# A hybrid encoder layer on one core: forward differences and mask of the chunk scan also by matmuls, one of four decayed C products on VectorE, summing up and gating set apart

## The chip, the cores and the metric

The kernel runs on one core of a Trainium2 chip. The metric is device time in microseconds (us), the median of several executions. Before the change the three shown gave a median of 1964.64 us, the lowest 1960.99 and the highest 1967.15.

Engines: TensorE (PE, with its weight loads PEld), VectorE (DVE), ScalarE (ACT), GpSimd (POOL), SyncE (SP, which only issues DMAs here). Each works through its own queue of instructions in order; semaphores tie them together.

## The reference, cut to what matters

A layer has an input projection, differential attention, a bidirectional state-space scan, an output projection and a mixture of 16 experts, for two sequences: a sample of 1024 tokens (8 chunks of 128) and a prompt of 512 (4 chunks). The change lies in the last part of the scan. With cs the running sum of a = dt * a_neg within a chunk, for each head and each direction:

```python
a_cs = jnp.cumsum(a, axis=-1)
lmat = segsum_exp(a)                       # exp(cs[l] - cs[s]) where s <= l, else 0
cb = jnp.einsum('bclgn,bcsgn->bcgls', cc, bc)
y_diag = jnp.einsum('bcgls,bcgrls,bcsgrp->bclgrp', cb, lmat, xf)
y_off = jnp.einsum('bclgn,bcgrpn,bcgrl->bclgrp', cc, prev, jnp.exp(a_cs))
return y_diag + y_off
```

The forward and the backward result are summed, the skip term xs * d_skip is added, and the sum is multiplied by silu(z) ("gated"). There are 8 heads in two groups of four that share B and C.

## The kernel before, in words

**Units.** After attention, the kernel builds the states of all chunks, and then makes the outputs in units. A unit is one chunk, one group of four heads, one direction: 4 units a chunk, 32 for the first sequence and 16 for the second. Unit number n4 has chunk step cc = n4 // 4 (the chunks are taken from the last to the first), group (n4 // 2) % 2, and direction n4 % 2 (even is forward, odd backward). For every unit there are these steps:

1. TensorE, `rows_of` (L2200): one matmul, 128 x 512, spreads the running sums over all partitions of a PSUM bank, `row_bank(n)`; four banks in turn.
2. ScalarE, `row_exp` (L1037): er = exp of that bank.
3. GpSimd (L681): cr = er * C, the decayed C product, into one of four buffers.
4. The decay matrix dl. Odd (backward) units: TensorE, `diff_of`, adds two matmuls into the same bank, minus the running sums of the rows (L2243) and the mask (L2245, identity times `neg_r`), and ScalarE takes one exp of 512 columns (L1081). Even (forward) units: VectorE, `masked`, adds the mask while it copies the bank to dl (L1644), and ScalarE takes four exps of 128 columns with a bias for each head (L1086).
5. VectorE (L1678): mr = dl * CB. CB comes from four matmuls a chunk, `cb_of` (L2254).
6. TensorE: four matmuls with mr (L2287) and four with cr (L2290) add the unit's output to the chunk's bank. The forward state of the first chunk and the backward state of the last one are zero, so that the two units concerned in each of those chunks have only the four matmuls with mr.

After the last unit of a chunk VectorE's `combined` adds the skip term in four instructions (L1654) and multiplies by the gate (L1658). GpSimd also scans the backward states between chunks (L687, L692). ScalarE makes the high part (L1076) and VectorE and GpSimd the low part (L1663, L666) of four slices of the attention output in between.

**Order.** All order is written out by hand. TensorE, for each n4: `rows_of(n4 + 4)`, on n4 % 4 == 1 `cb_of` of the next chunk, `diff_of(n4 + 2)` (on odd n4 only), then it waits for mr and cr and issues the unit. ScalarE: `row_exp(n4 + 2)`, then dl of n4. VectorE: `masked(n4 + 2)`, mr of n4, and on n4 % 4 == 0 `combined` of the chunk before. GpSimd: four cr of the chunk, then the state scan. `rows_of(n4 + 4)` may overwrite its bank once the unit n4 has left it: for odd units when dl is done (`l_done`), for even ones when `masked` is (`d_done`). dl and mr have three buffers each. mr of n4 waits until the unit n4 - 3 is done on TensorE; TensorE waits on `z_used` before it starts the bank of the chunk two back. After the last unit of a sequence `combined` ends the stage; squares on ScalarE (L1098) and more follow.

Of the kernel before, what the change touches and what calls it, by code (L numbers as in the profile page):

```python
# [19 lines left out]
P = 128  # L20
# [57 lines left out]
def hybrid_encoder(nc, x, w_in, w_out, w_moe, params, consts, rope, gains, y):  # L78
# [4 lines left out]
    def at(name, kb, shape, dt=F32):  # L83
        return nc.alloc_sbuf_tensor_at(name, shape, dt, offset=base + int(kb * KB) // 32 * 32)

    def sem(name):
        return ctx.enter_context(nc.semaphore(name))

    with ctx:
# [41 lines left out]


        ident_r = at("ident_r", S0 + 12, [P, P], F32R)
        neg_r = at("neg_r", S0 + 12.5, [P, P], F32R)
        csT = at("csT", S0 + 13, [P, 2, P], F32R)
        csX = at("csX", S0 + 8, [P, 2, 512], F32R)
        a_dir = at("a_dir", S0 + 14, [P, 2, P])
# [135 lines left out]
        xt_done, bt_done, xf_done, bt_out, xs_done = (sem("xt_done"), sem("bt_done"), sem("xf_done"), sem("bt_out"),  # L273
                                                      sem("xs_done"))
        st_done, st_out, scan_b_done = sem("st_done"), sem("st_out"), sem("scan_b_done")
        cb_done, row_done, e_done, d_done, l_done = (sem("cb_done"), sem("row_done"), sem("e_done"),
                                                     sem("d_done"), sem("l_done"))
        m_done, c_done, yh_done = sem("m_done"), sem("c_done"), sem("yh_done")
        a_split, csT_done, diff_done = sem("a_split"), sem("csT_done"), sem("diff_done")
        z_in = [sem("z_in0"), sem("z_in1")]  # L280
# [88 lines left out]
        def row_bank(n):  # L369

            return pb[(6, 7, 2, 3)[n % 4]]

        LATE = NE - 2

# [189 lines left out]
        def _(pool):  # L564
# [10 lines left out]
            for s, (t0, nt, blocks, cap) in enumerate(SEQS):  # L575
# [66 lines left out]
                        a_dir[:, d, 0:16 * nt].rearrange("p (t n) -> p t n", n=16)[:, :, 8 * d:8 * d + 8],  # L642
                        dts[:, 6, 0:16 * nt].rearrange("p (t n) -> p t n", n=16)[:, :, 8 * d:8 * d + 8]))
                own.step(pool.tensor_copy(ident_r[:, :], ident))
                own.step(pool.tensor_copy(neg_r[:, :], c("neg_b")))
                own.wait()
                pool.memset(mark[0:1, 7:8], 0.0).then_inc(a_split, 1)

# [20 lines left out]
                for cc in range(nt):  # L669
                    k = 8 * s + cc  # L670
                    ch = nt - 1 - cc
                    if cc == nt // 2 + 1 - s:
                        if s == 0:
                            pool.wait_ge(yh_done, 16)
                        att_lo_p(1)
                    for u in range(4):
                        g, d, n = u // 2, u % 2, 4 * k + u
                        pool.wait_ge(e_done, n + 1)
                        if cc:
                            pool.wait_ge(yh_done, n - 3)  # L680
                        pool.tensor_tensor(  # L681
                            cr[s][:, n % 4, :].rearrange("p (h l) -> p h l", h=4),
                            er[s][:, n % 4, :].rearrange("p (h l) -> p h l", h=4),
                            xbc[:, 6 + g, 2 + ch * P:2 + ch * P + P].unsqueeze(1).to_broadcast([P, 4, P]),
                            ALU.mult).then_inc(c_done, 1)
                    if 1 <= ch - 1 <= nt - 2:
                        own.link(pool.tensor_tensor(  # L687
                            scan_t[:, :].rearrange("p (h q) -> p h q", h=SH),
                            state[1][:, ch - 1, :].rearrange("p (h q) -> p h q", h=SH),
                            dts[:, 8, (ch - 1) * 16 + 8:(ch - 1) * 16 + 16].unsqueeze(2).to_broadcast([P, SH, 64]),  # L690
                            ALU.mult))
                        pool.tensor_tensor(state[1][:, ch - 2, :], state[1][:, ch - 2, :], scan_t[:, :],  # L692
                                           ALU.add).then_inc(scan_b_done, 1)
                        pool.wait_ge(scan_b_done, 6 * s + cc + 1)
# [118 lines left out]
        def _(act):  # L813
# [63 lines left out]
            for s, (t0, nt, blocks, cap) in enumerate(SEQS):  # L877
# [154 lines left out]
                def row_exp(n4):  # L1032
                    n = 32 * s + n4
                    act.wait_ge(row_done, n + 1)
                    if n4 >= 4:
                        act.wait_ge(c_done, n - 3)
                    act.activation(er[s][:, n % 4, :], row_bank(n), ACT.Exp).then_inc(e_done, 1)  # L1037

                turned_b(0)
# [27 lines left out]
                for n4 in range(4 * nt):  # L1067
                    n = 32 * s + n4
                    cc, g, d = n4 // 4, (n4 // 2) % 2, n4 % 2
                    if n4 + 2 < 4 * nt:  # L1070
                        row_exp(n4 + 2)
                    for k in range(4):
                        if n4 == (3 * k + 2 if s else 4 * k + 8):
                            if s == 0:
                                act.wait_ge(yh_done, 4 * (k + 1))
                            act.activation(mix_hi[:, mix_at[k], 0:L], qT[:, k, 0:L], ACT.Copy).then_inc(mix_hi_done, 1)  # L1076
                    if d:
                        act.wait_ge(diff_done, n // 2 + 1)
                        if n4 >= 3:
                            act.wait_ge(m_done, n - 2)  # L1080
                        ins = act.activation(dl[:, n % 3, :], row_bank(n), ACT.Exp)  # L1081
                    else:
                        act.wait_ge(d_done, n // 2 + 1)
                        for hh in range(4):
                            col = (nt - 1 - cc) * 16 + 4 * g + hh
                            ins = act.activation(dl[:, n % 3, hh * P:(hh + 1) * P], dl[:, n % 3, hh * P:(hh + 1) * P],  # L1086
                                                 ACT.Exp, bias=dts[:, 7, col:col + 1])
                    ins.then_inc(l_done, 1)
                end()


# [176 lines left out]
        def _(dve):  # L1268
# [88 lines left out]
            for s, (t0, nt, blocks, cap) in enumerate(SEQS):  # L1357
# [276 lines left out]
                end()  # L1634


                def masked(n4):
                    n = 32 * s + n4
                    if n4 % 2:
                        return  # L1640
                    dve.wait_ge(e_done, n + 1)
                    if n4 >= 3:
                        dve.wait_ge(m_done, n - 2)
                    tt(dl[:, n % 3, :].rearrange("p (h l) -> p h l", h=4),  # L1644
                       row_bank(n).rearrange("p (h l) -> p h l", h=4),
                       c("neg_f").unsqueeze(1).to_broadcast([P, 4, P]), ALU.add).then_inc(d_done, 1)

                def combined(cc):

                    k = 8 * s + cc  # L1650
                    tk = slice(2 + (nt - 1 - cc) * P, 2 + (nt - cc) * P)
                    dve.wait_ge(yh_done, 4 * k + 4)
                    for jj in range(4):
                        own.step(stt(out=xbc[:, jj, tk], in0=xbc[:, jj, tk], scalar=p_("d_skip", jj),  # L1654
                                     in1=pb[4 + cc % 2][:, jj * P:(jj + 1) * P], op0=ALU.mult, op1=ALU.add))
                    own.wait()
# [9 lines left out]
                masked(0)  # L1666
                masked(1)
                for n4 in range(4 * nt):
                    n = 32 * s + n4
                    cc, g, d = n4 // 4, (n4 // 2) % 2, n4 % 2  # L1670
                    k = 8 * s + cc
                    if n4 + 2 < 4 * nt:
                        masked(n4 + 2)
                    dve.wait_ge(l_done, n + 1)
                    dve.wait_ge(cb_done, k + 1)
                    if n4 >= 3:
# [2 lines left out]
                       dl[:, n % 3, :].rearrange("p (h l) -> p h l", h=4),  # L1679
                       pb[cc % 2][:, g * P:(g + 1) * P].unsqueeze(1).to_broadcast([P, 4, P]), ALU.mult  # L1680
                       ).then_inc(m_done, 1)
                    if n4 % 4 == 0 and n4:
                        combined(cc - 1)
                    if n4 in ((10, 26), (6, 10))[s]:
                        k = 2 * ((10, 26), (6, 10))[s].index(n4)
                        dve.wait_ge(yh_done, 4 * t0 + n4 - 2)
# [2 lines left out]

                nh = L // BLK  # L1690

                combined(nt - 1)
                end()
                phase(dve, ph + 4, phase_dve)
                for k in range(4, KT):
# [299 lines left out]
        def _(pe):  # L1995
# [37 lines left out]
            for s, (t0, nt, blocks, cap) in enumerate(SEQS):  # L2033
# [158 lines left out]
                def rows_of(n4):  # L2192

                    n = 32 * s + n4
                    if n4 >= 4 and n4 % 2:
                        pe.wait_ge(l_done, n - 3)
                    elif n4 >= 4:
                        pe.wait_ge(d_done, n // 2 - 1)
                    i, b, u = csT_place(nt, n4)
                    mm(row_bank(n), unit_row[:, 8 * b + u:8 * b + u + 1].to_broadcast([P, P]), csX[:, i, :],  # L2200
                       start=True, stop=True).then_inc(row_done, 1)
# [32 lines left out]
                def diff_of(n4):  # L2234

                    n = 32 * s + n4
                    if n4 % 2 == 0 or n4 >= 4 * nt:
                        return
                    pe.wait_ge(e_done, n + 1)
                    i, b, u = csT_place(nt, n4)  # L2240
# [4 lines left out]
                    mm(out, ident_r[:, :], neg_r[:, :].unsqueeze(1).to_broadcast([P, 4, P]), start=False, stop=True,  # L2245
                       skip_group_check=True).then_inc(diff_done, 1)

                def cb_of(cc):
# [11 lines left out]
                rows_of(2)  # L2260
                rows_of(3)
                cb_of(0)
                diff_of(1)
                for n4 in range(4 * nt):
                    n = 32 * s + n4
# [8 lines left out]
                        cb_of(cc + 1)  # L2274
                    diff_of(n4 + 2)
                    pe.wait_ge(m_done, n + 1)
                    pe.wait_ge(c_done, n + 1)
                    if n4 == 0:
                        pe.wait_ge(st_out, 2 * (8 * s + nt))
                    if d == 1 and ch <= nt - 3:  # L2280
# [274 lines left out]
```

## Time and profile before

| what | value |
|---|---|
| median of 3 runs | 1964.64 us (1960.99 to 1967.15) |
| span of the profiled execution | 1964.9 us, 0.26 us over the median |
| PE busy | 1847.5 us, 94% |
| DVE busy | 1462.8 us, 74% |
| ACT busy | 1062.9 us, 54% |
| POOL busy | 315.1 us, 16% |
| units of the first sequence on TensorE, first to last | 503.90 to 562.25 us |
| units of the second sequence | 920.41 to 946.75 us |

No time outside the span is given for the profiled execution; the span stands for its time. In the tables of instructions a row is one instruction or a run of like ones. The end of a matmul is modelled, so starts are the safer numbers: from one `rows_of` (L2200) to the next is one turn of TensorE's loop. Most of the 1965 us is the expert stage; the scan's units take 84.7 us of it.

### The profile page before, as it was taken

What the parts mean: (1) busy time and instruction counts of PE and PEld (TensorE: products, weight loads), DVE (VectorE), ACT (ScalarE), POOL (GpSimd) and SP (SyncE); (2) the same over time, 40 slices, a digit from 0 to 9 for tenths busy, and PEclk for the clock granted to TensorE, in tenths of its full rate; (3) what the DMA queues carried; (4) which work ended last, traced back from release to release, by engine and by line L of the source; (5) the groups of instructions that cost most, each with busy time, mean ns of one, the idle gap of its engine ahead of it and who ended that gap; (6) DMA issues with size and microseconds to landing.
All of it is one profiled execution on the core that took longest, in us unless ns stands there. A gap on an engine that the chain in (4) does not pass through costs nothing.

```text
span 1964.9 us, 31666 instructions
## 1 busy us (share of the span) xinstructions
PE 1847.5 (94%) x11554; PEld 1651.2 (84%) x11554; DVE 1462.8 (74%) x2272; ACT 1062.9 (54%) x1536; POOL 315.1 (16%) x334
## 2 busy tenths in 40 slices
PE   6999998998999999978969999999999999999995
PEld 6888876887679978756868999999999999999994
DVE  4445777998876578887677777778877777878786
ACT  4324337896751432386435665555556555565574
POOL 1000002221940100034210111001121111011110
PEclk9999999999999999988978999999999999999998
DMA  5333230000131523200346777777777777777886
GB/s 208 102 104 134 80 117 11 1 1 1 33 147 69 215 76 97 97 12 17 124 183 225 251 257 240 230 259 247 254 267 259 244 234 242 259 258 246 304 277 237
DMA packets 62755, 325.13 MB, mean 165 GB/s; under 512 B 8336, under 2 KB 14608, under 8 KB 32464
## 3 DMA queue, kind: packets, MB, share of 16 engines
q1 hardware_dynamic: 46640, 265.55, 38.0%
q0 software_dynamic: 16032, 58.47, 10.2%
q8 instruction: 53, 0.87, 0.2%
q14 instruction: 30, 0.25, 0.0%
HBM read 287.55 MB, written 34.87 MB: 164 GB/s over the span
## 4 chain that ended last, share of the span: by engine, by line
PE 80%; DVE 10%; ACT 5%; issue 3%; DMA 1%; POOL 1%; SPq 0%; POOLq 0%; DVEq 0%; ACTq 0%
PE psum L2437 20%; PE psum L2001 10%; PE psum L2003 10%; PE psum L2002 10%; PE psum L2438 9%; PE psum L2460 3%; PE psum L2459 3%; PE psum L2152 3%; PE psum L2131 2%; PE psum L2140 1%; PE psum L2132 1%; DVE wlo L1275 1%; DVE conv_acc L1436 1%; ACT prob L980 1%; PE psum L2229 1%
## 5 line engine op out<-in xcount | busy, mean ns | idle before, releaser
L2437 PE MATMUL psum<-xT,whi 128*128 128x384 f32 x1024 | 295.3, 360 | 1.2 <-DVE xT L1977 1.2
L2437 PE MATMUL psum<-xT,whi_x 128*128 128x384 f32 x1024 | 293.7, 359 | 0.0
L1906 DVE TENSOR_TENSOR wlo_x<-wraw_x,whi_x 128x2048 fp32r<-128x2048 f32 x96 | 218.4, 2287 | 59.1 <-ACT whi_x L1213 59.1
L2438 PE MATMUL psum<-xT,wlo 128*128 128x192 f32 x1024 | 257.1, 251 | 0.0
L2438 PE MATMUL psum<-xT,wlo_x 128*128 128x192 f32 x1024 | 256.4, 250 | 0.0
L2001 PE MATMUL psum<-ht_hi,whi 128*128 128x512 f32 (+1 forms) x624 | 238.6, 382 | 12.2 <-DVE ht_lo L1297 6.8
L2002 PE MATMUL psum<-ht_lo,whi 128*128 128x512 f32 (+1 forms) x624 | 235.5, 377 | 0.0
L2003 PE MATMUL psum<-ht_hi,wlo 128*128 128x512 f32 (+1 forms) x624 | 235.3, 377 | 0.0
L1906 DVE TENSOR_TENSOR wlo<-wraw,whi 128x2048 fp32r<-128x2048 f32 x94 | 213.5, 2283 | 16.2 <-ACT whi L1213 16.2
L2438 PEld LDWEIGHTS psum<-xT,wlo 128*128 128x128 f32 x1024 | 196.7, 192 | 0.6
L2438 PEld LDWEIGHTS psum<-xT,wlo_x 128*128 128x128 f32 x1024 | 195.6, 191 | 0.0
L2437 PEld LDWEIGHTS psum<-xT,whi 128*128 128x128 f32 x1024 | 193.3, 189 | 2.2 <-issue 1.6
L2437 PEld LDWEIGHTS psum<-xT,whi_x 128*128 128x128 f32 x1024 | 192.2, 188 | 0.0
L1213 ACT ACTIVATE whi_x<-wraw_x 128x2048 fp32r<-128x2048 f32 x96 | 179.9, 1906 | 1.1 <-DMA wraw_x<-moe_chunks 1.0
L1213 ACT ACTIVATE whi<-wraw 128x2048 fp32r<-128x2048 f32 x94 | 177.7, 1909 | 1.7 <-DMA wraw<-moe_chunks 1.7
L2001 PEld LDWEIGHTS psum<-ht_hi,whi 128*128 128x128 f32 x624 | 120.0, 192 | 35.9 <-DVE wlo L1275 7.8
L2003 PEld LDWEIGHTS psum<-ht_hi,wlo 128*128 128x128 f32 x624 | 120.0, 192 | 21.1
L2002 PEld LDWEIGHTS psum<-ht_lo,whi 128*128 128x128 f32 x624 | 120.3, 193 | 20.1
L1275 DVE TENSOR_TENSOR wlo<-wraw,whi 128x2048 fp32r<-128x2048 f32 x46 | 105.2, 2287 | 40.3 <-ACT whi L822 40.1
L1225 ACT ACTIVATE hid<-hm 128x192 fp32r<-128x192 f32 x128 | 40.5, 364 | 167.4 <-DVE hm L1921 167.4
L822 ACT ACTIVATE whi<-wraw 128x2048 fp32r<-128x2048 f32 x46 | 87.8, 1909 | 62.4 <-PE psum L2003 62.4
L2001 PE MATMUL psum<-whi,mix_hi 128*128 128x256 f32 x384 | 110.9, 289 | 4.0 <-DVE x L1722 2.3
(378 smaller groups left out, 4109.1 us busy)
## 6 DMA issues: line engine op xcount, KB each, us to landing
wraw<-moe_chunks SPq DMA_DIRECT2D x96, 1024.0 KB, 5.9
wraw_x<-moe_chunks SPq DMA_DIRECT2D x96, 1024.0 KB, 6.3
wraw<-w_in_chunks SPq DMA_DIRECT2D x36, 1024.0 KB, 4.9
wraw<-w_out_chunks SPq DMA_DIRECT2D x8, 1024.0 KB, 5.5
xin<-x POOLq DMA_DIRECT2D x12, 512.0 KB, 5.7
acc_scratch<-x POOLq DMA_DIRECT2D x12, 512.0 KB, 3.3
h_scratch<-h POOLq DMA_DIRECT2D x12, 512.0 KB, 4.1
fin<-acc_scratch SPq DMA_DIRECT2D x11, 512.0 KB, 10.9
```

What stands on the lines that cost most here:

```text
L822: act.activation(whi[:, g % 2, :, :], wraw[:, g % 2, :].rearrange("p (k n) -> p k n", k=KT), ACT.Copy).then_inc(w_hi_done, 1)
L1213: act.activation(moe_hi[i % 4], moe_raw[i % 4].rearrange("p (k n) -> p k n", k=KT), ACT.Copy).then_inc(w_hi_done, 1)
L1275: tt(wlo[:, g % 2, :, :], wraw[:, g % 2, :].rearrange("p (k n) -> p k n", k=KT), whi[:, g % 2, :, :].bitcast(F32), ALU.subtract).then_inc( ...
L1906: tt(moe_lo[i % 4], moe_raw[i % 4].rearrange("p (k n) -> p k n", k=KT), moe_hi[i % 4].bitcast(F32), ALU.subtract).then_inc(w_lo_done, 1)
L2001: mm(out, wh, xh, start=first, stop=False, **kw)
L2002: mm(out, wh, xl, start=False, stop=False, **kw)
L2003: return mm(out, wl, xh, start=False, stop=final, **kw)
L2152: last = mm(pb[6 + (w // 4) % 2][:, (w % 4) * P:(w % 4 + 1) * P], wgtT[:, w % 2, kk * P:(kk + 1) * P], v[:, kk, h * P:(h + 1) * P], start= ...
L2437: mm(bank[:, 0:2 * TOK], hi[:, k, cols], xT[:, k, :], start=(k == 0), stop=False)
L2438: last = mm(bank[:, 0:TOK], lo[:, k, cols], xT[:, k, 0:TOK], start=False, stop=(k == KT - 1))
L2459: mm(bank_p, hid[:, k, P:256], hi[:, :, k, :], start=(k == 0), stop=False)
L2460: last = mm(bank_p, hid[:, k, P:256], lo[:, :, k, :], start=False, stop=(k == KT - 1))
```

## The change

Even units get their decay matrix in the way of the odd ones: `diff_of` now runs for every unit, with the mask of its direction (`neg_r[0]` forward, `neg_r[1]` backward; the forward mask is one more copy, made by GpSimd before the scan), and ScalarE takes one exp of 512 columns. `masked` and the four exps with a bias go. The fourth decayed C product of a chunk (group 1, backward) is made by VectorE in `last_c`, after mr of the second unit; it has its own semaphore `c_last`. `combined` is cut in two: `summed_up` stays after mr of the first unit of the next chunk, `gated` comes after mr of its third unit. All rows now wait for `l_done`.

```diff
-                    for u in range(4):
+                    for u in range(3):                      # GpSimd: cr
                         g, d, n = u // 2, u % 2, 4 * k + u
...
-                    if n4 >= 4:
-                        act.wait_ge(c_done, n - 3)
+                    if n4 >= 4:
+                        c_made(act, n - 4)
...
-                    if d:
-                        act.wait_ge(diff_done, n // 2 + 1)
-                        ...
-                    else:
-                        act.wait_ge(d_done, n // 2 + 1)
-                        for hh in range(4):
-                            ins = act.activation(dl[:, n % 3, hh * P:(hh + 1) * P], ..., ACT.Exp, bias=...)
+                    act.wait_ge(diff_done, n + 1)
+                    if n4 >= 3:
+                        act.wait_ge(m_done, n - 2)
+                    act.activation(dl[:, n % 3, :], row_bank(n), ACT.Exp).then_inc(l_done, 1)
...
-                def masked(n4):
...
+                def last_c(cc):
+                    n = 4 * (8 * s + cc) + 3
+                    tk = slice(2 + (nt - 1 - cc) * P, 2 + (nt - cc) * P)
                     dve.wait_ge(e_done, n + 1)
+                    if cc:
+                        dve.wait_ge(yh_done, n - 3)
+                    tt(cr[s][:, 3, :].rearrange("p (h l) -> p h l", h=4),
+                       er[s][:, 3, :].rearrange("p (h l) -> p h l", h=4),
+                       xbc[:, 7, tk].unsqueeze(1).to_broadcast([P, 4, P]), ALU.mult).then_inc(c_last, 1)
...
-                    if n4 % 4 == 0 and n4:
-                        combined(cc - 1)
+                    if n4 % 4 == 0 and cc:
+                        summed_up(cc - 1)
+                    if n4 % 4 == 1:
+                        last_c(cc)
+                    if n4 % 4 == 2 and cc:
+                        gated(cc - 1)
...
-                    if n4 >= 4 and n4 % 2:                  # rows_of
-                        pe.wait_ge(l_done, n - 3)
-                    elif n4 >= 4:
-                        pe.wait_ge(d_done, n // 2 - 1)
+                    if n4 >= 4:
+                        pe.wait_ge(l_done, n - 3)
...
-                    if n4 % 2 == 0 or n4 >= 4 * nt:         # diff_of
+                    if n4 >= 4 * nt:
                         return
...
+                diff_of(0)
                 diff_of(1)
...
-                    pe.wait_ge(c_done, n + 1)
+                    c_made(pe, n)
```

## Rows read from the trace of the kernel before

**Rows 1.** The page: busy time by engine, and the chain that ended last.

```profile
PE 1847.5 (94%) x11554; PEld 1651.2 (84%) x11554; DVE 1462.8 (74%) x2272; ACT 1062.9 (54%) x1536; POOL 315.1 (16%) x334
PE 80%; DVE 10%; ACT 5%; issue 3%; DMA 1%; POOL 1%; SPq 0%; POOLq 0%; DVEq 0%; ACTq 0%
```

**Rows 2.** Windows: length, busy PE, PEld, DVE, ACT, POOL, then clock, DMA.

```profile
503.90:562.25 58.35, 54.18 (x566) 39.67 (x566) 46.80 (x82) 45.73 (x111) 51.69 (x44) 1.00 0.16 51
920.40:946.75 26.35, 24.32 (x262) 18.09 (x262) 20.97 (x38) 21.85 (x55) 22.24 (x20) 1.00 0.21 72
546.40:554.80 8.40, 8.40 (x90) 6.23 (x91) 6.95 (x13) 6.13 (x16) 6.82 (x7) 1.00 0.28 81
```

**Rows 3.** The chain, last chunk of the first sequence: start us, us, what.

```profile
557.27 0.04 DVE xbc L1654
...
558.43 0.06 DVE xbc L1658
...
559.04 0.69 DVE mr L1678
559.78 0.45 PE psum L2287 x4
...
562.27 0.04 DVE xbc L1654
...
563.43 1.84 DVE xbc L1658
```

**Rows 4.** TensorE's timeline, steady units: start us, us of the instruction.

```profile
546.38 0.49 PE L2200 MATMUL psum<-csX,unit_row 128*128 128x512 f32 x1
...
547.88 0.49 PE L2200 MATMUL psum<-csX,unit_row 128*128 128x512 f32 x1
...
549.82 0.49 PE L2200 MATMUL psum<-csX,unit_row 128*128 128x512 f32 x1
550.24 0.45 PE L2287 MATMUL psum<-mr,xf 128*64 128x128 f32 x4
...
551.32 0.50 PE L2200 MATMUL psum<-csX,unit_row 128*128 128x512 f32 x1
...
553.71 0.49 PE L2200 MATMUL psum<-csX,unit_row 128*128 128x512 f32 x1
```

**Rows 5.** Groups by line in 503.90 to 562.25: busy, mean ns, idle before.

```profile
L681 POOL TENSOR_TENSOR cr<-er,xbc 128x512 f32<-128x512 f32 x30 | 34.2, 1167 | 2.4 <-PE psum L2290 2.0
L1678 DVE TENSOR_TENSOR mr<-dl,psum 128x512 f32<-128x512 f32 x31 | 20.6, 681 | 6.5 <-ACT dl L1086 5.6 <-ACT dl L1081 0.9
L1081 ACT ACTIVATE dl<-psum 128x512 f32<-128x512 f32 x16 | 9.5, 591 | 1.4 <-PE psum L2245 1.3
L1663 DVE TENSOR_TENSOR mix_lo<-qT,mix_hi 128x1024 fp32r<-128x1024 f32 x2 | 2.7, 1326 | 0.0
```

**Rows 6.** TensorE's timeline, second sequence's start: start us, us, idle before.

```profile
918.24 0.40 PE L2245 MATMUL psum<-neg_r,ident_r 128*128 128x512 f32 x1
...
920.41 0.45 PE L2287 MATMUL psum<-mr,xf 128*64 128x128 f32 x4 [1.55 <-DVE mr L1678]
...
922.81 0.66 PE L2287 MATMUL psum<-mr,xf 128*64 128x128 f32 x8
923.39 0.50 PE L2200 MATMUL psum<-csX,unit_row 128*128 128x512 f32 x1
```

**Rows 7.** ScalarE's timeline, one forward unit's four exps.

```profile
547.40 1.27 ACT L1086 ACTIVATE dl<-dl,dts 128x128 f32<-128x128 f32 x4
```

**Rows 8.** TensorE's timeline, a wait within the first sequence.

```profile
545.30 0.45 PE L2287 MATMUL psum<-mr,xf 128*64 128x128 f32 x4 [0.77 <-DVE mr L1678]
```

**Rows 9.** One line in the whole run: duration ns min/median/max; first, last start.

```profile
L1658 DVE TENSOR_TENSOR xbc<-xbc,zin x12: 693/1036/1844, 511.1 to 947.9; 128x512 f32<-128x512 f32 x12
```

**Rows 10.** TensorE idle before the 48 L2200, by what ended it: us, times.

```profile
  issue: 6.5, 38
```

**Rows 11.** SyncE's timeline: the load behind the z loads, and the next.

```profile
552.37 29.83 SPq L465 DMA_DIRECT2D wraw<-w_out_chunks  x2
```

More of the change, by code:

```diff
@@ L133, in hybrid_encoder @@
         ident_r = at("ident_r", S0 + 12, [P, P], F32R)
-        neg_r = at("neg_r", S0 + 12.5, [P, P], F32R)
+        neg_r = [at("neg_f_r", S0 + 6, [P, P], F32R), at("neg_b_r", S0 + 12.5, [P, P], F32R)]
         csT = at("csT", S0 + 13, [P, 2, P], F32R)
@@ L275, in hybrid_encoder @@
         st_done, st_out, scan_b_done = sem("st_done"), sem("st_out"), sem("scan_b_done")
-        cb_done, row_done, e_done, d_done, l_done = (sem("cb_done"), sem("row_done"), sem("e_done"),
-                                                     sem("d_done"), sem("l_done"))
+        cb_done, row_done, e_done, l_done = sem("cb_done"), sem("row_done"), sem("e_done"), sem("l_done")
+        c_last = sem("c_last")
         m_done, c_done, yh_done = sem("m_done"), sem("c_done"), sem("yh_done")
@@ L371, in row_bank, with c_made @@
             return pb[(6, 7, 2, 3)[n % 4]]
+        def c_made(eng, n):
+            if n % 4 == 3:
+                eng.wait_ge(c_last, n // 4 + 1)
+            else:
+                eng.wait_ge(c_done, 3 * (n // 4) + n % 4 + 1)
         LATE = NE - 2
@@ L644, in _ @@
                 own.step(pool.tensor_copy(ident_r[:, :], ident))
-                own.step(pool.tensor_copy(neg_r[:, :], c("neg_b")))
+                own.step(pool.tensor_copy(neg_r[0][:, :], c("neg_f")))
+                own.step(pool.tensor_copy(neg_r[1][:, :], c("neg_b")))
                 own.wait()
@@ L1076, in _ @@
                             act.activation(mix_hi[:, mix_at[k], 0:L], qT[:, k, 0:L], ACT.Copy).then_inc(mix_hi_done, 1)
-                    if d:
-                        act.wait_ge(diff_done, n // 2 + 1)
-                        if n4 >= 3:
-                            act.wait_ge(m_done, n - 2)
-                        ins = act.activation(dl[:, n % 3, :], row_bank(n), ACT.Exp)
-                    else:
-                        act.wait_ge(d_done, n // 2 + 1)
-                        for hh in range(4):
[L1085 to L1088, printed above, removed]
+                    act.wait_ge(diff_done, n + 1)
+                    if n4 >= 3:
+                        act.wait_ge(m_done, n - 2)
+                    act.activation(dl[:, n % 3, :], row_bank(n), ACT.Exp).then_inc(l_done, 1)
                 end()
@@ L1634, in _, with summed_up @@
                 end()
-                def masked(n4):
-                    n = 32 * s + n4
-                    if n4 % 2:
-                        return
+                def last_c(cc):
+                    n = 4 * (8 * s + cc) + 3
+                    tk = slice(2 + (nt - 1 - cc) * P, 2 + (nt - cc) * P)
                     dve.wait_ge(e_done, n + 1)
[L1642 to L1648, printed above, removed]
+                    if cc:
[3 more added lines that the diff above has]
+                       xbc[:, 7, tk].unsqueeze(1).to_broadcast([P, 4, P]), ALU.mult).then_inc(c_last, 1)
+                def summed_up(cc):
                     k = 8 * s + cc
@@ L1655, in combined, with gated @@
                                      in1=pb[4 + cc % 2][:, jj * P:(jj + 1) * P], op0=ALU.mult, op1=ALU.add))
+                def gated(cc):
+                    k = 8 * s + cc
+                    tk = slice(2 + (nt - 1 - cc) * P, 2 + (nt - cc) * P)
                     own.wait()
@@ L1664, in att_lo @@
                        ).then_inc(mix_lo_v, 1)
-                masked(0)
-                masked(1)
                 for n4 in range(4 * nt):
@@ L1671, in _ @@
                     k = 8 * s + cc
-                    if n4 + 2 < 4 * nt:
-                        masked(n4 + 2)
                     dve.wait_ge(l_done, n + 1)
@@ L1690, in _ @@
                 nh = L // BLK
-                combined(nt - 1)
+                summed_up(nt - 1)
+                gated(nt - 1)
                 end()
@@ L2244, in diff_of @@
                        start=False, stop=False, skip_group_check=True)
-                    mm(out, ident_r[:, :], neg_r[:, :].unsqueeze(1).to_broadcast([P, 4, P]), start=False, stop=True,
+                    mm(out, ident_r[:, :], neg_r[n4 % 2][:, :].unsqueeze(1).to_broadcast([P, 4, P]), start=False, stop=True,
                        skip_group_check=True).then_inc(diff_done, 1)
```

## The prediction, made before the change was run

> **What bounds the kernel now.** I read the page first. TensorE is busy 94% of the span and carries 80% of the chain that ended last [rows 1], but that is mostly the expert stage, which the change does not touch. So I looked for the stretches in which the changed lines run: from the first unit's matmuls to the last unit's, 503.90 to 562.25 us for the first sequence and 920.40 to 946.75 for the second, 58.35 + 26.35 = 84.7 us [rows 2]. Only these can move. The chain in order of time then shows that they lie on the path: it goes through TensorE's units, ends with `combined` on VectorE, and the stage behind begins only when its multiplication has ended [rows 3].
>
> Within the stretches no engine is alone in front: TensorE 54.2 us busy of 58.35, GpSimd 51.7, VectorE 46.8, ScalarE 45.7 [rows 2]. The question is which of them is late where. From 546.4 to 554.8 TensorE is busy all of 8.40 us [rows 2], and its timeline gives the price of each part of its loop by the distance from one `rows_of` to the next [rows 4]: 1.50 us (546.38 to 547.88) for rows and a full unit; 1.94 (547.88 to 549.82) with a pair of `diff_of` matmuls, so a pair costs 0.44; 2.39 (551.32 to 553.71) with a pair and `cb_of`, so that costs 0.45. Rows alone are 0.42 (549.82 to 550.24), a full unit 1.08. A unit without state takes 0.58 (922.81 to 923.39) [rows 6], 0.50 less.
>
> With these I sum TensorE's own work between first and last unit. A chunk without pairs is 4 x 1.50 + 0.45 = 6.45. First sequence: 8 x 6.45 = 51.6, and 15 pairs, 6.6, is 58.2; less five rows outside the stretch (one ahead of the first unit, four that the end does not need) 2.1, one `cb_of` 0.45, four short units 2.0: 53.7. The stretch is 58.35, so 4.7 us are gaps. Second sequence: 25.8 + 7 pairs 3.1 - 4.5 = 24.4, gaps 2.0. The gaps are waits for mr: in a chunk's second unit, where mr stands behind the whole of `combined` (0.77 us at 545.30 [rows 8], smaller ones in other chunks), and in the last chunk, where the unit at 559.78 waits for the mr of 559.04, behind `combined` from 557.27 on [rows 3]. The relief that the change gives to ScalarE, VectorE and GpSimd is worth at most these 6.7 us and the start. What it adds is put on TensorE.
>
> **The change part by part.**
>
> *TensorE.* Each of the 24 forward units gets a pair. Two pairs a sequence stand ahead of the first unit: `diff_of(0)`, and `diff_of(2)`, in the first turn of the loop. Between first and last unit 14 are added in the first sequence and 6 in the second: 20 x 0.44 = 8.8 us. The operands have the shape of the present pairs, so 0.44 should hold; 0.39 (one of the two alone, as modelled in 918.24 [rows 6]) and 0.50 are bounds (7.8 to 10 us). Can such a pair lie beside other work? Only in a gap, and the gaps shrink below. Above the stated 0.44 the bounds are kept for the range. TensorE's work becomes 53.7 + 6.2 = 59.9 and 24.4 + 2.6 = 27.0 us.
>
> *Start.* Before, the first unit came after mask on VectorE, four exps, and mr: in the second sequence from 918.64 (918.24 + 0.40), the end of the backward pair, to 920.41 [rows 6]. Now `diff_of(0)` takes the place of `diff_of(1)` and ends at 918.64; exp 0.04 + 0.59 [rows 5], to 919.27; then TensorE may do rows 4 (they wait now for `l_done`, not for the mask) and the pair of unit 2, 0.86, to 920.13; mr (0.68 [rows 5]) is there at 920.0. The first unit starts at 920.15, 0.26 earlier. The same for the first sequence: -0.5 in all. The units start together with a work list that is longer by nothing else.
>
> *ScalarE.* Four exps in 1.27 us [rows 7] become one of 0.59 [rows 5]: 24 x 0.68 = 16 us less, 45.7 to about 35 us in the first stretch. Off the path, so worth only what gaps it closes. In a turn of 1.94 us ScalarE has about 1.2 us of work; where a high part is put in, some 1.0 us (an estimate, 1024 columns against the 512 of 0.59), dl is ready some 2.6 us after the turn two back began, and needed at 3.9. The new waits (`diff_of` for `e_done`, `rows_of` for `l_done`) ask for results about one turn old. I take 0 for them. Nearest row for a wait that always costs: 0.17 us ahead of each `rows_of` (6.5 us in 38) [rows 10]; upper bound 20 x 0.17 = 3.4 us. Below zero is excluded, a wait gives nothing back.
>
> *VectorE.* Masks go, one product a chunk comes. From the end E of a chunk's last unit its queue is now: `summed_up` 1.16 (557.27 to 558.43 [rows 3]), mr 0.68, `last_c`, mr, `gated`, mr. The second unit's mr is ready at E + 1.9; TensorE asks for it at E + 1.94 + 0.42 + 0.45 + 0.44 = 3.25. So the gaps at second units close. The fourth unit's mr is ready at E + 3.2 + `last_c` + `gated`, asked for at 1.94 + 2.39 + 1.94 + 0.86 = 7.1. The product on VectorE is in no row; `gated`'s multiplication (two SBUF operands, same shape) is the nearest: 0.69 to 1.84 us, median 1.04 [rows 9]. I take 1.04 for each: ready at E + 5.3, with the 1.33 us low part [rows 5] that two chunks of a sequence have, 6.6. No gap. Both at 1.84: 6.9, and 8.2 with the low part: 1.1 us late in two chunks, some 0.4 in the two of the second sequence, whose low part is half as long: 3.0 us at most.
>
> *GpSimd.* Three products a chunk at 1.17 [rows 5] and the state scan, some 6.1 us of a chunk's 8.2, against 7.3 before. It makes cr up to four units ahead, so its own low part, one in each sequence during the scan, is hidden too. The extra mask copy lies ahead of the state scan, where it waits for ScalarE anyway. `gated` frees the z buffer later, so SP's z loads and the w_out load behind them, issued at 552.37 [rows 11], shift by some 4 us; the first use is behind the stage's end at 565.3 [rows 3]. Nothing for either.
>
> *End.* Once rows are no longer needed TensorE's turns are short and VectorE is late. From E = 557.27: mr of unit 29 no longer stands behind the gate, so its unit starts at E + 1.9 and not + 2.5. But now `last_c` and `gated` stand ahead of the mr of the last two units: unit 30 at E + 3.1, gate to 3.7, mr to 4.3, last unit 4.35 to 5.4. That was 5.0 before (557.27 to 562.27 [rows 3]). TensorE's work in it is two pairs, two full and two short units, 4.2: a gap of 1.2 a sequence stays. The end of `summed_up` and `gated` of the last chunk is as before.
>
> *Sum.* Added pairs +8.8; gaps 4.7 to 1.2 and 2.0 to 1.2, together -4.3; start -0.5: +4.0 us. The profiled execution's span is 1964.9, so 1968.9; the median shown lies 0.26 below it, so **1968.6 us**.
>
> **The rivals.**
>
> *A, the forecast:* TensorE sets the pace, 1968.6 by the sum, 1966.5 to 1971 with its small bounds.
>
> *B, the wait costs too:* TensorE pays 0.17 us with each added pair, +3.4: 1972.0. It ends on the slower side as soon as a pair costs over 0.54 us (0.44 and the 1.9 us that are left to 0.3%, over 20). For it: such a piece stands ahead of most rows [rows 10]. Against it: the present pairs have a wait as well, and 1.94 - 1.50 holds it already [rows 4].
>
> *C, VectorE late at fourth units:* `last_c` and `gated` both near 1.84, +3.0: 1971.6. It decides when the two take over 3.9 us together, 2.6 in chunks with the low part. The long durations of `gated` stand where GpSimd works too. The Trainium skill (SBUF — State Buffer, section "SBUF: two separate sides") says that a VectorE operation with two SBUF inputs and a GpSimd operation exclude each other for a whole instruction; the change makes one more such pair a chunk. As an estimate by that rule, a product meets at worst one of GpSimd's 1.1 us and its own 0.69, about 1.8; the trace's 1.84 agrees.
>
> *D, the pairs fall into gaps:* if TensorE only seemed full and VectorE and ScalarE set its pace, the pairs cost nothing and the gaps shrink as above: -4.3 - 0.5, 1959.8. For it: mr waits 6.5 us in all, mostly for exps [rows 5], and three engines are each over 75% busy [rows 2]. Against: 8.40 of 8.40 us [rows 2], and the even distances of rows 4.
>
> **How the numbers follow.** A 0.68, B 0.12, C 0.10, D 0.08, else 0.02. What a measurement of this kernel tells from no change is about 0.3%, 5.9 us. A is +4.0 with some 2 us of spread in the medians, so about one in six of it ends over +5.9; B mostly does, C half: slower 0.28. Faster needs D and luck: 0.04. The same: 0.68. Range 1962.5 to 1975.0: it leaves out D, and holds B and C with both bounds nearly added (4.0 + 3.4 + 3.0).
>
> **What the profile after would show.** Distances between `rows_of` of 1.94, 1.94, 1.94, 2.39 us in nearly all chunks, and windows where TensorE is full; the exps of dl 48 times 0.59; the stretches about 60.9 and 28.2 us long; no wait for mr at second units, one of about a microsecond in the last chunk. Distances over 2.0 without a wait on another engine would speak for B, a fourth unit that waits for mr for C. Distances of 1.5 with pairs in them would prove me wrong.

## The result, and the profile after

The changed kernel took 1971.44 us (median of 8 runs, 1967.74 to 1976.37) against 1962.11 us of the kernel before (8 runs): ratio 1.0051, 95% interval 1.0038 to 1.0064. Measured once more, beside the experiments, it was 1967.86 against 1961.68, ratio 1.0036 (1.0022 to 1.0049). So the change makes the kernel slower by some 6 to 9 us. The profiled execution has a span of 1974.4 us; the time reported for it is 1976.37.

The two stretches of units, windows as in [rows 2] (length; busy PE, PEld, DVE, ACT, POOL; clock, DMA), for the kernel after:

```profile
504.16:565.38 61.22, 60.62 (x595) 43.82 (x594) 42.58 (x76) 37.34 (x66) 43.45 (x37) 1.00 0.16 50
923.73:952.01 28.28, 27.68 (x275) 19.83 (x274) 20.36 (x36) 17.92 (x34) 18.37 (x17) 1.00 0.21 70
546.40:554.80 8.40, 8.40 (x82) 6.01 (x81) 5.76 (x13) 4.62 (x9) 4.08 (x4) 1.00 0.11 31
```

They grew from 58.35 to 61.22 us and from 26.35 to 28.28: 2.9 and 1.9, 4.8 us together. TensorE is busy all but 0.6 us of each, by the modelled ends. All other engines have less to do: ScalarE 37.3 where it had 45.7, GpSimd 43.5 where it had 51.7. The growth of 4.8 us is less than the 8.8 of 20 added pairs at 0.44 each: some 4 us of TensorE's gaps closed beside them.

TensorE's timeline, the answer to [rows 4]: the starts of `rows_of`, now L2204.

```profile
547.84 0.49 PE L2204 MATMUL psum<-csX,unit_row 128*128 128x512 f32 x1
548.17 0.38 PE L2247 MATMUL psum<-minus_row,csT 128*128 128x512 f32 x1
548.39 0.40 PE L2249 MATMUL psum<-neg_f_r,ident_r 128*128 128x512 f32 x1
...
549.79 0.49 PE L2204 MATMUL psum<-csX,unit_row 128*128 128x512 f32 x1
...
551.73 0.49 PE L2204 MATMUL psum<-csX,unit_row 128*128 128x512 f32 x1
...
553.67 0.50 PE L2204 MATMUL psum<-csX,unit_row 128*128 128x512 f32 x1
```

Each turn takes 1.94 or 1.95 us, forward units too, where they took 1.50. Turns with `cb_of` too are even now, 2.39 or 2.40 us throughout the first sequence; in the kernel before the same timeline has four of them at 2.89 to 3.23 us, which are the gaps at second units. The end of the first sequence in the chain, as [rows 3]:

```profile
560.06 0.07 DVE xbc L1654
...
561.69 0.69 DVE cr L1644
562.38 0.60 DVE mr L1679
562.98 0.60 DVE xbc L1663
563.58 0.61 DVE mr L1679
564.19 0.04 issue
564.23 0.45 PE psum L2292 x4
```

From the end of the last full chunk, 560.03, to the last unit's end, 565.38, are 5.35 us, against 5.0 before: the C product (L1644) and the gate (L1663) now stand ahead of the mr that the last units wait for. At the second sequence's start TensorE's timeline reads:

```profile
921.78 0.39 PE L2249 MATMUL psum<-neg_f_r,ident_r 128*128 128x512 f32 x1
...
923.73 0.45 PE L2292 MATMUL psum<-mr,xf 128*64 128x128 f32 x4
```

From the pair's end (921.78 + 0.39 = 922.17) to the first unit are 1.56 us, 1.77 before [rows 6].

The scan explains 4.8 us less 0.4 at its starts. The two profiled executions differ by 1974.4 - 1964.9 = 9.5 us. Cut at the same points of the work, the difference is 0.3 us ahead of the first stretch, 2.9 in it, 0.2 between the two, 1.9 in the second, 0.9 from there to the last 32 router matmuls of the second sequence, 3.1 in these matmuls, and 0.2 in all that follows. So 4.0 us lie at the router, far behind the scan, in code that the change does not touch. TensorE's timeline, before (L2379), then after (L2384):

```profile
1008.14 3.70 PE L2379 MATMUL psum<-par,h2T 128*128 128x16 f32 x32
```

```profile
1014.27 6.85 PE L2384 MATMUL psum<-par,h2T 128*128 128x16 f32 x32
```

And the windows of the kernel after around it (length, TensorE busy, granted clock, DMA):

```profile
1007.70:1011.50 3.80, 3.80 (x37) 1.00 0.83 338
1011.50:1014.20 2.70, 2.70 (x15) 0.52 0.96 387
1014.20:1021.20 7.00, 6.92 (x34) 0.50 0.26 104
```

The granted clock fell from 1.00 to 0.50 (2.4 to 1.2 GHz) at about 1011.6 us, 2.7 us ahead of these matmuls, while TensorE was busy and the DMAs were at work. In the kernel before it fell at about the same time, 1011.6, but there the last router matmuls ended at 1011.84. At the lower clock they took 6.85 us and not 3.70. The clock stays low to 1052.5 us (to 1042.3 before), but behind the router matmuls the two executions differ by those 0.2 us only. Whether the change brought this about, or chance, the experiments had to tell.

### The profile page after: what moved, and what is told of

Read it like the earlier page. It is cut to its first block, busy times and chain, and to the rows that moved or that the text cites. A ratio compares the mean times of both kernels' runs of the same rounds, so it can differ in the third digit from the quotient of the medians.

```text
span 1974.4 us, 31670 instructions
## 1 busy us (share of the span) xinstructions
PE 1867.2 (95%) x11602; PEld 1666.2 (84%) x11602; DVE 1455.5 (74%) x2260; ACT 1049.4 (53%) x1464; POOL 306.4 (16%) x324
## 4 chain that ended last, share of the span: by engine, by line
PE 81%; DVE 9%; ACT 5%; issue 3%; DMA 1%; POOL 0%; SPq 0%; POOLq 0%; DVEq 0%; ACTq 0%
PE psum L2442 20%; PE psum L2007 10%; PE psum L2009 10%; PE psum L2008 10%; PE psum L2443 9%; PE psum L2465 3%; PE psum L2464 3%; PE psum L2158 3%; PE psum L2137 2%; PE psum L2146 1%; PE psum L2138 1%; PE psum L2292 1%; DVE wlo L1275 1%; DVE conv_acc L1436 1%; ACT prob L988 1%
```

## The experiments

Theory P: TensorE sets the pace of the scan; a forward pair costs 0.44 us on it, and what the change takes off the other engines buys only the gaps. Theory K: a delay in the scan moves later work under the fall of the clock. The rivals stand in the expectations. A ratio is against the kernel before beside it, with its interval; the table at the end has the stretches of all.

**e1_fwd_only.** Forward units by matmul, the rest as before.

```diff
-                    for u in range(3):            # GpSimd, against the changed kernel
+                    for u in range(4):
...
-                        summed_up(cc - 1)
+                        combined(cc - 1)
-                    if n4 % 4 == 1:
-                        last_c(cc)
-                    if n4 % 4 == 2 and cc:
-                        gated(cc - 1)
```

> The forward differences and mask by matmuls alone; all four C products stay on GpSimd and summing up and gating stay together. Theory P (TensorE sets the pace, and a forward pair costs 0.44 us on it): the first sequence's units take about 60.6 us (58.35 before, 61.15 after), the second's about 28.0 (26.35, 28.26), so this part alone carries all of the change's cost in the scan, +4 us there. Rival (the cost comes from the C product on VectorE and the split, by waits at fourth units): the stretches stay below 59.5 and 27 us and the kernel is within 2 us of before. In total: theory P +4 us if only the scan counts, +9 us if theory K (below, at the shift) holds.

Measured: 1969.56 us, ratio 1.0040 (1.0025 to 1.0055). Windows of its stretches:

```profile
501.82:562.69 60.87, 60.20 (x595) 43.81 (x594) 36.05 (x68) 37.33 (x66) 51.52 (x45) 1.00 0.16 50
916.43:944.66 28.23, 27.33 (x275) 19.83 (x274) 18.92 (x32) 17.91 (x34) 21.96 (x21) 1.00 0.21 70
```

4.4 us more than before, nearly all of the change's 4.8. The forward pairs carry it. The gaps at second units are closed here too, without the other two parts: in the first sequence no turn with `cb_of` takes over 2.40 us. What those two parts add to the pairs, e8 sets apart.

**e2_c_split_only.** The C product and the split, without the forward pairs. The product is counted on the semaphore of the mask (`d_done`), whose wait counts change with it.

```diff
-                    for u in range(4):            # GpSimd, against the kernel before
+                    for u in range(3):
...
-                        combined(cc - 1)
+                        summed_up(cc - 1)
+                    if n4 % 4 == 1:
+                        last_c(cc)
+                    if n4 % 4 == 2 and cc:
+                        gated(cc - 1)
```

> The C product on VectorE and the split of summing up and gating alone; forward units keep mask on VectorE and four exps. Theory P: TensorE's work between first and last unit stays 53.7 and 24.4 us and its gaps at second units close; stretches of about 55.5 and 25.3 us, 3 to 4 us less than before in all, so the kernel is faster than before by 3 us or more. Rival (VectorE, with seven or more instructions a chunk, and ScalarE now set the pace): stretches 58 and 26 us or longer, no gain.

Measured: 1968.79 us, ratio 1.0032 (1.0022 to 1.0042): slower, not faster. Theory P as I had extended it fails here: without the pairs, TensorE is not the only one that counts. Windows:

```profile
505.56:563.46 57.90, 54.70 (x566) 39.66 (x566) 52.49 (x90) 46.14 (x111) 45.38 (x36) 1.00 0.17 52
918.43:947.65 29.22, 25.30 (x262) 18.07 (x262) 26.88 (x42) 22.13 (x55) 18.18 (x16) 1.00 0.20 65
```

VectorE is busy 26.9 of 29.2 us in the second sequence, where it was 21.0 of 26.35. The C product is why. Its line in this kernel, then two instructions of the timelines, VectorE's and GpSimd's:

```profile
L1662 DVE TENSOR_TENSOR cr<-er,xbc x12: 684/1247/2650, 506.4 to 944.0; 128x512 f32<-128x512 f32 x12
```

```profile
536.42 2.65 DVE L1662 TENSOR_TENSOR cr<-er,xbc 128x512 f32<-128x512 f32 x1
536.15 2.37 POOL L673 TENSOR_TENSOR mix_lo<-qT,mix_hi 128x1024 fp32r<-128x1024 f32 x1
```

The product takes 0.68 us alone and ended 0.55 us after GpSimd's low part had ended (539.07 against 538.52): it stood nearly still while GpSimd worked. It is the exclusion behind the 1.84 us of [rows 9], and longer. In the kernel before, that longest gate and the GpSimd instruction beside it read:

```profile
562.32 2.41 POOL L666 TENSOR_TENSOR mix_lo<-qT,mix_hi 128x1024 fp32r<-128x1024 f32 x1 [3.81 <-PE psum L2290]
563.43 1.84 DVE L1658 TENSOR_TENSOR xbc<-xbc,zin 128x512 f32<-128x512 f32 x1
```

It is the same low part. The gate began 1.11 us into it and ended 0.54 us after it; the product of e2 began 0.27 us into it and ended 0.55 us after it. The Trainium skill (SBUF — State Buffer, "SBUF: two separate sides") says of a VectorE operation with two SBUF inputs and a GpSimd operation that reads SBUF that whichever starts first holds the other out for its whole instruction; these rows agree.

**e3_shift.** A plain delay.

```diff
+                    if n4 == 4 * nt - 1:          # after the waits for mr and cr
+                        i, b, u = csT_place(nt, n4)
+                        for _ in range(9 if s else 13):
+                            mm(row_bank(n), unit_row[...], csX[:, i, :], start=True, stop=True)
```

> The kernel before with idle work put on TensorE right before the last unit of each sequence: 13 and 9 repeats of a rows matmul (0.215 us each), which delays all behind by 2.8 and 1.9 us, as much as the scan's stretches grew in the changed kernel. Theory K (the delay makes the granted clock's fall near 1011.8 us land on TensorE's busy router matmuls, and on the first expert's): the kernel is some 9 us slower than before, twice the delay, and the last 32 router matmuls take over 5 us where they took 3.70. Rival S (a delay costs itself, and the other 4.7 us of the changed kernel come from something that the change itself does): +4.7 us.

Measured: 1969.52 us, ratio 1.0040 (1.0027 to 1.0054), +7.8 us. The repeats cost more than planned (13 in 3.2 us): the stretches were 61.76 and 28.82, 5.9 us over before. The interval, 5.3 to 10.6 us, holds the delay itself and excludes twice the delay, 11.8. In its trace the last router matmuls took 3.74 us, and the clock fell at 1010.3, near their end. K in the strong form, that a delay always lands there, is refuted.

**e4_before_again.** The kernel before, unchanged.

> The kernel before, unchanged, for a second trace and for the spread of its runs. Ratio 1.000 within 0.002. Theory K: its runs spread over 8 us as before, and mean granted clock goes with the time, run by run; the trace shows the clock falling between 1008 and 1012 us. If the clock falls at another place relative to the work than in the first trace, the time of the router stage differs by up to 4 us between two traces of one kernel.

Measured: 1963.33 us (12 runs, 1959.28 to 1969.0), ratio 1.0007 (0.9997 to 1.0018). The stretches are 58.29 and 26.31, within 0.06 of the first trace; the clock fell at 1008.2 (first trace: 1011.6), and the last router matmuls took 3.96. The difference of 1.6 us between two copies of one kernel is the scale on which all other medians here must be read.

**e5_split_only.** Summing up and gating set apart, nothing else.

> Only summing up and gating set apart; four C products on GpSimd, mask on VectorE and four exps for forward units, as before. Theory P: gating no longer stands ahead of the second unit's mr, so the gaps of 0.4 to 0.8 us there close, and nothing new competes with GpSimd for SBUF: stretches of 56 to 57 us and 25.5 to 26 us (58.3 and 26.3 before), 2 to 3 us less in all. Rival (GpSimd, 51.7 us busy of 58.35, is the one that would be late next): stretches as before, within 0.5 us.

Measured: 1963.68 us, ratio 1.0012 (1.0001 to 1.0022); stretches 57.60 and 25.85, 1.25 us less than before. The gain in the scan is half of what I expected; in the time of the kernel it does not show, the ratio even lies a little above 1.

**e6_last_c_only.** The C product on VectorE, nothing else.

> Only the fourth C product of a chunk on VectorE, all else as before. Theory L (on VectorE the product has two SBUF inputs and waits for GpSimd's running instruction, up to 2.65 us in the trace of the C product with the split): the product takes over 1.2 us in the median and the stretches are longer than before, 59 to 61 us and 28 to 30 us. Rival (the harm in the second sequence came from where the gating was put): stretches 58.3 and 26.3 or shorter, since GpSimd is relieved.

Measured: 1970.32 us, ratio 1.0038 (1.0025 to 1.0052). Stretches 62.63 and 27.83; in the first one the granted clock was 0.97 in the mean, with a fall at 536 to 544 us (0.79 in those 8 us), which by my estimate costs it some 2 us of its 62.63 (8 x 0.21 is 1.7). The second had full clock, and is 1.5 us longer than before. Its C product took 0.99 us in the median and 2.25 at most, less than I wrote. So this part alone does harm, though GpSimd has 9 us less to do in the first sequence (42.3 busy where it had 51.7).

**e7_after_again.** The changed kernel, unchanged.

> The changed kernel once more, for a second trace. Theory K2 (the change costs 4.8 us in the two scan stretches, the rest of the measured 10 is where the granted clock falls in that execution): stretches again 61.2 and 28.3 us, to 0.2; outside them the span lies anywhere between 1873 and 1885 us, as in the traces so far, and goes with the mean granted clock. Rival (the change costs another 5 us at a fixed place): the part outside the stretches is again near 1885, and the same stage as in the first trace (the last router matmuls of the second sequence, 6.85 us) is long.

Measured: 1967.86 us, ratio 1.0036 (1.0022 to 1.0049), span of the trace 1965.9. Windows:

```profile
501.73:562.94 61.21, 60.61 (x595) 43.82 (x594) 42.56 (x76) 37.34 (x66) 43.44 (x37) 1.00 0.16 50
919.56:947.83 28.27, 27.67 (x275) 19.84 (x274) 20.36 (x36) 17.93 (x34) 18.36 (x17) 1.00 0.21 70
```

Both stretches agree with the first trace to 0.01 us. Outside them are 1965.9 - 89.5 = 1876.4 us, where the first trace had 1974.4 - 89.5 = 1884.9: 8.5 us between two traces of one kernel. The last router matmuls this time:

```profile
1009.22 3.74 PE L2384 MATMUL psum<-par,h2T 128*128 128x16 f32 x32
```

3.74 us and not 6.85. The rival, a fixed second cost of 5 us, is refuted. Of the 8.5 us, 2.4 lie ahead of the first stretch, 1.7 between the stretches, 4.0 at the router and 0.3 behind it.

**e8_fwd_split.** The changed kernel with the C product back on GpSimd.

> The changed kernel with all four C products back on GpSimd. Theory P: TensorE still sets the pace, so the C product's move was worth nothing in the changed kernel: stretches 61.2 and 28.3 us within 0.4 (a little less in the last chunk, where the product stood ahead of a mr). Rival (GpSimd with four products is late again beside the longer turns): over 62 and 29 us.

Measured: 1969.46 us, ratio 1.0034 (1.0020 to 1.0047); stretches 60.61 and 27.67. Both 0.6 us less than with the product on VectorE, a little more than I allowed for: even where TensorE sets the pace the product costs. It is in the last chunk, in the first sequence 4.75 us where the changed kernel has 5.35; the turns ahead of it are the same. Against e1 the stretches are 0.8 us shorter, so with the pairs in place the split gives 0.8 us and the product takes 1.2.

**e9_mask_twice.** Each unit's mask matmul issued twice in the changed kernel.

```diff
+                    mm(out, ident_r[:, :], neg_r[n4 % 2][...], start=False, stop=False, skip_group_check=True)
                     mm(out, ident_r[:, :], neg_r[n4 % 2][...], start=False, stop=True, ...)
```

> The changed kernel with each unit's mask matmul issued twice (the mask is added twice, which leaves exp at zero where it was). Theory P: in the changed kernel all that is added to TensorE within the stretches is paid in full: 29 and 13 repeats of 0.22 us, +6.4 and +2.9 us, stretches of 67.6 and 31.1 us. Rival D (TensorE only seems full, VectorE and ScalarE set its pace): under half of that, below 64.5 and 29.8 us.

Measured: 1982.53 us, ratio 1.0106 (1.0091 to 1.0120). Windows:

```profile
503.61:570.97 67.36, 67.01 (x624) 49.30 (x623) 43.06 (x76) 39.18 (x65) 40.93 (x36) 1.00 0.14 43
928.08:958.87 30.79, 30.44 (x288) 22.31 (x287) 20.02 (x36) 18.55 (x33) 17.87 (x16) 1.00 0.18 59
```

+6.1 and +2.5 of the 6.4 and 2.9 us of added work: it is paid in full but for some tenths in the last chunk. TensorE sets the pace of the changed kernel; rival D is refuted. This trace also bears on K: the clock fell at 1020.65 us, 0.4 us behind the start of the last router matmuls (1020.28). With 12 us more of work ahead of them the fall came 9 us later than in the kernel before; it is not tied to a time.

**e10_mask_twice_before.** The same repeat in the kernel before, on backward units only.

> The same repeat in the kernel before, where only backward units have the matmul: 15 and 7 repeats in the stretches, 3.3 and 1.5 us of TensorE's work, in a kernel with 4.7 and 2.0 us of gaps. Theory P: the gaps stand at a chunk's second unit and behind combined, and take in only the repeats that come right ahead of such a wait (some 4 and 2 of them): stretches of 60.5 to 61.5 and 27.3 to 27.7 us. Rival D: the gaps take most of it in, below 59.3 and 26.8.

Measured: 1968.08 us, ratio 1.0042 (1.0026 to 1.0057). Windows:

```profile
502.51:563.01 60.50, 57.44 (x581) 42.48 (x581) 48.01 (x82) 46.28 (x111) 51.49 (x44) 1.00 0.16 50
919.21:946.59 27.38, 25.92 (x269) 19.38 (x269) 21.55 (x38) 21.96 (x55) 22.14 (x20) 1.00 0.20 69
```

+2.15 and +1.0 of 3.3 and 1.5 us: two thirds come through. So the kernel before was bound mostly by TensorE too, and its gaps took a third.

**e11_split_late_gate.** e5, and the last chunk's mr ahead of the gate.

```diff
-                    if n4 % 4 == 2 and cc:
+                    if n4 % 4 == 2 and 1 <= cc < nt - 1:
                         gated(cc - 1)
...
+                gated(nt - 2)
                 summed_up(nt - 1)
                 gated(nt - 1)
```

> Only summing up and gating set apart, and in the last chunk the gate of the chunk before moved behind the last unit's mr: no forward pairs, no C product on VectorE. Theory P: the last chunk's units 29 to 31 find their mr ready, about 0.7 us less in each sequence than with the split alone (57.60 and 25.85): 56.9 and 25.2 us, 2.5 us less than before in all, some 0.1% of the kernel, less than can be told in the time. Rival (the last chunk waits for something else, ScalarE's exps): no less than the split alone.

Measured: 1963.08 us, ratio 1.0002 (0.9993 to 1.0011). Stretches 57.14 and 25.37, 2.2 us less than before, the shortest of all; 0.5 us less in each than with the split alone, where 0.7 was expected. In the kernel's time that is nothing that can be told: no version here beats the kernel before.

| kernel | 1st stretch | 2nd | both, against before | ratio |
|---|---|---|---|---|
| before | 58.35 | 26.35 | | |
| after | 61.22 | 28.28 | +4.8 | 1.0051; 1.0036 |
| e1 forward pairs only | 60.87 | 28.23 | +4.4 | 1.0040 |
| e2 C product and split | 57.90 | 29.22 | +2.4 | 1.0032 |
| e3 delay | 61.76 | 28.82 | +5.9 | 1.0040 |
| e4 before again | 58.29 | 26.31 | -0.1 | 1.0007 |
| e5 split only | 57.60 | 25.85 | -1.25 | 1.0012 |
| e6 C product only | 62.63 (clock 0.97) | 27.83 | +5.8 | 1.0038 |
| e7 after again | 61.21 | 28.27 | +4.8 | 1.0036 |
| e8 after, C on GpSimd | 60.61 | 27.67 | +3.6 | 1.0034 |
| e9 mask twice, after | 67.36 | 30.79 | +13.5 | 1.0106 |
| e10 mask twice, before | 60.50 | 27.38 | +3.2 | 1.0042 |
| e11 split, late gate | 57.14 | 25.37 | -2.2 | 1.0002 |

**The rest of the time.** Every run has its mean granted clock beside it. Over 67 runs of the kernel before (median 1961.75) and 20 of the changed one (1969.26), at a clock of 0.977 the medians are 1961.79 (15 runs) and 1967.75 (6 runs), at 0.975 they are 1964.07 (14) and 1970.25 (3). At the same clock the change costs 6.0 to 6.2 us, where the two traces' scans give 4.4 net; the other 1.5 of the medians' 7.5 us go with a lower mean clock, 0.9753 against 0.9773 (means over the runs). This is not a cause shown: the groups are small, and the clock is a mean over the same span whose length is compared. Each kernel above has such a surplus over the growth of its stretches, from 1.4 us (e7) to 6.3 (e9), and the copy of the kernel before has 1.7. Outside the scan the executions differ by as much: over the thirteen traces the first unit starts at 501.7 to 505.6 us, and from the end of the first stretch to the start of the second are 352.2 to 358.4 us, 358.15 and 356.6 in the two traces of the kernel before.

## Why the prediction was right, and where it was short

**TensorE's price list was right.** The pair was put at 0.44 us; the turns are 1.94 with it. The stretches were given as 60.9 and 28.2 us (the work of 59.9 and the gap of 1.2 make 61.1), and are 61.22 and 28.28. e1 shows that the pairs alone do it, e9 that added work is paid in full.

**The gaps that close were right for the changed kernel.** No unit in the middle of it waits for mr. In the last chunk a gap of 5.35 - 4.2 = 1.15 us is left (1.2 forecast); the timeline shows about half of it as idle, since ends are modelled. The prediction worked with all three parts at once; e1 shows that the forward part alone closes the gaps at second units. Rival D, that the pairs fall into gaps, fails on e1 and e9; e10 shows that it was a third right for the kernel before.

**The last chunk was right:** 5.4 us were worked out from the end of the last full chunk, 5.35 measured. **The start too:** 0.26 us earlier was forecast, 0.21 is what came (1.77 to 1.56).

**B is refuted** (turns of 1.94 to 1.96 in the middle of the stretches, so the new waits cost nothing there). **C, VectorE late at fourth units, did not occur** in the changed kernel, though its mechanism is real: e2 and e6 show the C product held up by GpSimd to 2.65 and 2.25 us. The bound of 1.84 us was too low, and the row was misread. The prediction explained the 1.84 by a GpSimd instruction of 1.1 us and the gate's own 0.69, and said that the trace agreed. It did not: the instruction beside that gate was the 1024-column low part of 2.41 us, and the gate came late enough in it to wait 1.3 us only. Nor is a low part of GpSimd's that is "hidden" from GpSimd's own queue hidden from VectorE, which can be made to wait for nearly all of it. That this did no harm in the changed kernel is in part luck. There the product began first, by 0.05 us, and the low part had to wait, 2.86 us for 2.4:

```profile
537.00 0.68 DVE L1644 TENSOR_TENSOR cr<-er,xbc 128x512 f32<-128x512 f32 x1
537.05 2.86 POOL L674 TENSOR_TENSOR mix_lo<-qT,mix_hi 128x1024 fp32r<-128x1024 f32 x1
```

The second trace (e7) has the same order. Whether TensorE's long turns would have hidden the opposite order is not shown. In the changed kernel the product took 0.68 us in the median and 1.18 at most.

**The step that fell short is the last one, from the scan to the kernel.** The sum gave +4.0 and the scan cost 4.8 in its stretches, 4.4 with the earlier starts. But "A is +4.0 with some 2 us of spread in the medians" took the rest of the kernel as fixed. Measured were +9.3 and +6.2 us in the two comparisons. Both medians are over the 0.3% line that I had put at 5.9 us, an outcome to which I gave 0.28 (the interval of the second comparison, 1.0022 to 1.0049, reaches below it). The direction of the shift is right. That the absolute time, 1971.44 us, is only 2.8 us from the 1968.6 of the forecast is luck in part: the forecast was counted from 1964.64, the median of three runs, and the eight runs beside the result gave 1962.11. From there the sum gives 1966.1, 5.3 us too little. The traces show one place of such a surplus: the execution profiled after had its clock fall 2.7 us ahead of the last router matmuls, which took 3.1 us more than before, and it was the slowest of its 8 runs.

**What stays open.** Of the 7.5 us by which the pooled medians differ, the scan explains 4.4. Open are the 1.5 that go with the lower mean clock, and the remaining 1.5 or so at equal clock. A delay alone (e3) shows a surplus of 1.9 us with an interval that holds zero. A systematic link between a shift and the place of the fall can be neither shown nor excluded with these runs.

## What to carry to other kernels

Read the price of each piece of a loop from the distance between two starts of the same instruction on the engine that is full, and sum the loop by it: that forecast both stretches to 0.3 us, while busy shares of 93, 89, 80 and 78% said little. Relief for engines beside it is worth the gaps and no more, and it must not be paid for on the full engine. Moving one product of four with two SBUF inputs from GpSimd to VectorE took 9 us off GpSimd in the first sequence and still made the kernel slower (e6, ratio 1.0038): the two engines then hold each other up. And when a row is used as the bound of a wait, look at what ran beside it and how far it had got.

## What the runs showed of the hardware

A granted clock of 0.50 for 31 to 41 us occurs in this kernel at the routing stage in every trace. Its fall came at 1004.5 to 1012.6 us in twelve traces and at 1020.65 in e9's, while the end of the last 32 router matmuls moved between 1007.9 and 1026.8. Counted from the start of these matmuls there are three places. In eight traces the fall came 3.1 to 3.5 us behind it, near their end, they took 3.65 to 3.96 us, and the clock was low for 31 us. In four (e2, e8, e9, e11) it came 0.3 to 0.4 us behind it, they took 6.50 to 6.59 us, and the clock was low for 37 to 38 us. In after it came 2.7 us ahead, they took 6.85 us, and the clock was low for 41 us. Two executions of one program, 0.01 us apart in 89.5 us of scan, were 8.5 us apart in the rest. VectorE's product of two SBUF inputs, 0.68 us alone, took 2.65 beside a GpSimd instruction of 2.37 that had begun 0.27 us earlier; where the product began 0.05 us ahead, it took 0.68 and the GpSimd instruction 2.86.
